# Value stage from token tiles laid out transposed, with the norm's scale taken apart

### What is the reference?

```python
def rmsnorm(x, g):
    xf = x.astype(jnp.float32)
    y = xf * lax.rsqrt(jnp.mean(xf * xf, axis=-1, keepdims=True) + RMS_EPS)
    return (y * g.astype(jnp.float32)).astype(x.dtype)
...
    h = rmsnorm(x, ln_g)
    z = h @ w_in
...
    k = rotary(k.astype(jnp.float32).reshape(B, T, RET_HEADS, RET_DIM), pos) * (RET_DIM ** -0.5)
    v = v.astype(jnp.float32).reshape(B, T, RET_HEADS, RET_DIM)
    o, s_new = retention(q, k, v, s0.astype(jnp.float32))
```

### What was edited?

The host lays every tile out transposed (`xt`: features on the partitions, tokens in the columns), so that it comes in as the matmuls read it. The transposes and the scaling of tokens before them are gone. The sum of squares of a token now runs over partitions: ScalarE squares the tile, VectorE sums the 16 blocks, and a matmul with a matrix of ones sums the partitions and puts the result on all of them.

For the former half the tile is multiplied by the gain alone; the scale is squared and multiplied into the rotary table of the former keys (once for `k`, once for `v`), by a multiplication after the stage. For the core's own 9 tiles VectorE takes the reciprocal of the root (128x128) and multiplies gain and scale in by 16 instructions of 128x128 for each tile.

The first four tiles are worked off by quarters of the contraction, as quarters of the weight blocks land. Column block 1 of the first six tiles follows, and from tile 6 on the two units of a tile stand together. The units use six PSUM banks in place of four. The loads of the second column block's weights wait for the first value unit; the key weights' loads keep their rule (slot free after the last use).

```diff
--- before.py
+++ after.py
@@ -28,10 +28,7 @@
...
 NSLOT = 4
-V_GROUPS = ((0, 6), (6, 12), (12, 17))
-V_UNITS = [(n, cb) for a, b in V_GROUPS for cb in range(2) for n in range(a, b)]
-V_NORM = [n if n < 6 else min(2 * n - 5, V_UNITS.index((n, 0)) - 1) for n in range(17)]
-V_AHEAD = [0 if n < 5 else 1 if n == 5 else V_NORM[n] - 2 for n in range(17)]
+V_UNITS = [(n, cb) for cb in range(2) for n in range(6)] + [(n, cb) for n in range(6, 17) for cb in range(2)]
 TB = [(0, 512), (512, 512), (1024, 128)]
@@ -183,7 +180,7 @@
...
 
-    k.xp, k.xprev, k.xs = din("xp", [TP, D]), din("xprev", [TP, D]), din("xs", [TS, D])
+    k.xp, k.xs, k.xt = din("xp", [TP, D]), din("xs", [TS, D]), din("xt", [17, 128, D])
     k.mem = din("mem", [NMEM, D])
@@ -222,6 +219,7 @@
...
     k.m4 = sb("m4", [128, 4], F32)
+    k.ones = sb("ones", [128, 128], F32)
     k.PS = es.enter_context(nc.psum_tensor("PS", [128, 8, 512], F32))
@@ -272,6 +270,10 @@
...
     oof = k.oo[:, :, :].rearrange("p a t -> p (a t)")
+    k.xsq = [oof[:, 0:D], mkf[:, 0:D]]
+    k.ssp = ra(16384, 1024, F32)
+    k.sso = [mkf[:, 2048 + 128 * i:2176 + 128 * i] for i in range(2)]
+    k.rso = [mkf[:, 2304 + 128 * i:2432 + 128 * i] for i in range(2)]
     k.xn2 = oof.bitcast(BF16)[:, 0:2 * D].rearrange("p (a d) -> p a d", a=2)
@@ -399,7 +401,7 @@
...
         pe.wait_ge(*S["v_nev"].at(n - 1))
-    elif n >= 2:
+    elif n >= 19:
         pe.wait_ge(*S["v_nev"].at(n - 2))
@@ -422,47 +424,63 @@
...
 
-def pe_v_unit(k, pe, idx, half):
+def pe_v_unit(k, pe, n, cb, quarter=None):
 
     S, W = k.S, k.W
-    n, cb = V_UNITS[idx]
-    if idx >= 4:
-        pe.wait_ge(*S["a_v"].at(*V_UNITS[idx - 4]))
+    idx = V_UNITS.index((n, cb))
+    if idx >= 6 and not quarter:
+        pe.wait_ge(*S["a_v"].at(*V_UNITS[idx - 6]))
     src, t0 = (k.hprevT, 128 * n) if n < 8 else (k.hT, 128 * (n - 8))
-    for kc in range(KC) if half is None else range(8 * half, 8 * half + 8):
-        ins = pe.matmul(psf(k, idx % 4), src[:, kc, t0:t0 + 128], W.tile(k.wv[cb][kc // 8])[:, kc % 8, :], start=kc == 0, stop=kc == KC - 1)
-    if half != 0:
+    for kc in range(KC) if quarter is None else range(4 * quarter, 4 * quarter + 4):
+        ins = pe.matmul(psf(k, idx % 6), src[:, kc, t0:t0 + 128], W.tile(k.wv[cb][kc // 8])[:, kc % 8, :], start=kc == 0, stop=kc == KC - 1)
+    if quarter in (None, 3):
         ins.then_inc(*S["p_v"].tick(n, cb))
+        for j in k.wv[cb]:
+            k.used[j] = ("p_v", (n, cb))
+
+
+def pe_v_sums_prev(k, pe, half):
+
+    S = k.S
+    pe.wait_ge(*S["v_x2"].at(4 * half + 3))
+    pe.matmul(psf(k, 6 + half), k.ones[:], k.ssp[:, 512 * half:512 * half + 512], start=True, stop=True).then_inc(*S["p_xs"].tick("prev", half))
+
+
+def pe_v_sums(k, pe, n):
+
+    S = k.S
+    pe.wait_ge(*S["v_x2"].at(n))
+    pe.wait_ge(*(S["a_xd"].at(n - 2) if n >= 10 else S["v_xi"].at("m", n - 8)))
+    pe.matmul(psf(k, 6 + n % 2, 128), k.ones[:], k.sso[n % 2], start=True, stop=True).then_inc(*S["p_xs"].tick(n))
...
 
-    S, W = k.S, k.W
-    for n in range(4):
-        pe_norm(k, pe, n)
-        if n == 0:
-            pe.wait_ge(*W.landed(k.wv[0][0]))
+    S = k.S
+    for m in range(4):
+        pe.wait_ge(*S["v_nev"].at(m))
+        for q in range(m):
+            pe_v_unit(k, pe, m, 0, q)
+        pe.wait_ge(*S["d_v%d" % m].at("wv", 0))
+        for n in range(m + 1):
+            pe_v_unit(k, pe, n, 0, m)
+    pe.wait_ge(*S["v_nev"].at(4))
+    pe_v_unit(k, pe, 4, 0)
+    pe.wait_ge(*S["v_on"].at("ones"))
+    pe_v_sums_prev(k, pe, 0)
+    pe.wait_ge(*S["v_nev"].at(5))
+    pe_v_unit(k, pe, 5, 0)
+    for q in range(4):
+        pe.wait_ge(*S["d_v%d" % q].at("wv", 1))
+        for n in range(6):
+            pe_v_unit(k, pe, n, 1, q)
+    pe_v_sums_prev(k, pe, 1)
+    for n in range(6, 17):
+        if n + 2 < 17:
+            pe_v_sums(k, pe, n + 2)
         pe.wait_ge(*S["v_nev"].at(n))
         pe_v_unit(k, pe, n, 0)
-    pe.wait_ge(*W.landed(k.wv[0][1]))
-    for n in range(4):
-        if n == 2:
-            pe_norm(k, pe, 4)
         pe_v_unit(k, pe, n, 1)
-    nn = 5
-    for idx, (n, cb) in enumerate(V_UNITS):
-        if idx < 4:
-            continue
-        while nn < 17 and V_NORM[nn] <= idx:
-            pe_norm(k, pe, nn)
-            nn += 1
-        for j in k.wv[cb]:
-            pe.wait_ge(*W.landed(j))
-        if cb == 0:
-            pe.wait_ge(*S["v_nev"].at(n))
-        pe_v_unit(k, pe, idx, None)
-        for j in k.wv[cb]:
-            k.used[j] = ("p_v", (n, cb))
 
@@ -1197,8 +1215,8 @@
...
     S = k.S
+    pe_v(k, pe)
     pe.wait_ge(*S["d_idb"].total())
-    pe_v(k, pe)
     pe_heads(k, pe, pe_k(k, pe))
@@ -1212,7 +1230,7 @@
...
     j, so = n % 2, 4 * (n % 2)
-    if n >= 2:
+    if n >= 19:
         act.wait_ge(*S["p_nt"].at(n - 2))
@@ -1242,16 +1260,53 @@
...
 
+def act_v_square(k, act, n):
+    S = k.S
+    act.wait_ge(*S["d_x%d" % (n % 4)].at(n))
+    if n >= 2:
+        act.wait_ge(*S["v_x2"].at(n - 2))
+    act.activation(out=k.xsq[n % 2], in_=k.xload[:, n % 4, :], func=AF.Square).then_inc(*S["a_x2"].tick(n))
+
+
+def act_v_out(k, act, n, cb):
+    S = k.S
+    act.wait_ge(*S["p_v"].at(n, cb))
+    act.activation(out=k.vtok[:, n, 512 * cb:512 * cb + 512], in_=psf(k, V_UNITS.index((n, cb)) % 6), func=AF.Copy).then_inc(*S["a_v"].tick(n, cb))
+
+
+def act_v_root(k, act, n):
+    S = k.S
+    act.wait_ge(*S["p_xs"].at(n))
+    if n >= 10:
+        act.wait_ge(*S["v_nev"].at(n - 2))
+    act.activation(out=k.rso[n % 2], in_=psf(k, 6 + n % 2, 128), func=AF.Sqrt, bias=RMS_EPS, scale=1.0 / D).then_inc(*S["a_xd"].tick(n))
+
+
 def act_v(k, act):
     S = k.S
-    nn = 0
-    for idx, (n, cb) in enumerate(V_UNITS):
-        while nn < 17 and V_AHEAD[nn] <= idx:
-            act.wait_ge(*S["d_x%d" % (nn % 4)].at(nn))
-            act_norm(k, act, nn, k.xload[:, nn % 4, :])
-            nn += 1
-        act.wait_ge(*S["p_v"].at(n, cb))
-        act.activation(out=k.vtok[:, n, 512 * cb:512 * cb + 512], in_=psf(k, idx % 4), func=AF.Copy).then_inc(*S["a_v"].tick(n, cb))
+    for n in range(4):
+        act_v_square(k, act, n)
+    for n in range(4):
+        act_v_out(k, act, n, 0)
+    for n in (4, 5):
+        act_v_square(k, act, n)
+        act_v_out(k, act, n, 0)
+    for n in (6, 7, 8):
+        act_v_square(k, act, n)
+    for n in range(6):
+        if n == 3:
+            act_v_square(k, act, 9)
+        act_v_out(k, act, n, 1)
+    act_v_root(k, act, 8)
+    act.wait_ge(*S["v_xi"].at("r", 1))
+    act.activation(out=k.stat[:, 26:28], in_=k.ssp[:, TP - 2:TP], func=AF.Sqrt).then_inc(*S["a_xh"].tick("hx"))
+    for n in range(6, 17):
+        act_v_out(k, act, n, 0)
+        if n + 4 < 17:
+            act_v_square(k, act, n + 4)
+        act_v_out(k, act, n, 1)
+        if n + 3 < 17:
+            act_v_root(k, act, n + 3)
 
@@ -1614,24 +1669,68 @@
...
 
+def dve_v_gain(k, dve, n):
+
+    S = k.S
+    dve.wait_ge(*S["d_x%d" % (n % 4)].at(n))
+    dve.tensor_tensor(out=k.hprevT[:, :, 128 * n:128 * n + 128], in0=k.xload[:, n % 4, :].rearrange("p (k t) -> p k t", k=KC),
+                      in1=k.gT[:, 0, :].unsqueeze(2).broadcast_to([128, KC, 128]), op=ALU.mult).then_inc(*S["v_nev"].tick(n))
+
+
+def dve_v_sum(k, dve, n):
+
+    S = k.S
+    dve.wait_ge(*S["a_x2"].at(n))
+    if n >= 10:
+        dve.wait_ge(*S["p_xs"].at(n - 2))
+    dst = k.ssp[:, 128 * n:128 * n + 128] if n < 8 else k.sso[n % 2]
+    dve.reduce_sum(out=dst, in_=k.xsq[n % 2].rearrange("p (k t) -> p t k", k=KC), axis=AX.X).then_inc(*S["v_x2"].tick(n))
+
+
+def dve_v_inverse(k, dve, half):
+
+    S = k.S
+    r = k.ssp[:, 512 * half:512 * half + 512]
+    dve.wait_ge(*S["p_xs"].at("prev", half))
+    dve.tensor_scalar(out=r, in0=psf(k, 6 + half), scalar1=1.0 / D, scalar2=RMS_EPS, op0=ALU.mult, op1=ALU.add).then_inc(*S["v_xi"].tick("m", half))
+    dve.wait_ge(*S["v_xi"].at("m", half))
+    dve.reciprocal(out=r, in_=r).then_inc(*S["v_xi"].tick("r", half))
+
+
+def dve_v_scale(k, dve, n):
+
+    S = k.S
+    r, x = k.rso[n % 2], k.xload[:, n % 4, :].rearrange("p (k t) -> p k t", k=KC)
+    dve.wait_ge(*S["a_xd"].at(n))
+    dve.reciprocal(out=r, in_=r).then_inc(*S["v_xr"].tick(n))
+    dve.wait_ge(*S["v_xr"].at(n))
+    for kc in range(KC):
+        ins = dve.scalar_tensor_tensor(out=k.hT[:, kc, 128 * (n - 8):128 * (n - 7)], in0=x[:, kc, :], scalar=k.gT[:, 0, kc:kc + 1],
+                                       in1=r, op0=ALU.mult, op1=ALU.mult)
+    ins.then_inc(*S["v_nev"].tick(n))
+
+
 def dve_v(k, dve):
     S = k.S
-    for n in range(17):
-        dve_norm_scale(k, dve, n, k.xload[:, n % 4, :])
-        if n == 0:
-            dve.wait_ge(*S["d_norm"].at("norm"))
-        dve_v_out(k, dve, n)
-
-
-def dve_v_out(k, dve, n):
-    S = k.S
-    if n < 8:
-        dve_norm_out(k, dve, n, k.hprevT, n, 0)
-    else:
-        dve_norm_out(k, dve, n, k.hT, n - 8, 0)
-    if n == 7:
-        dve.wait_ge(*S["v_nev"].at(7))
```

(56 more changed lines are left out.)

### What did one profiled run look like?

How to read it: one execution, slowest core, us unless ns; L and a number is a source line. 1 busy time by engine, 2 the same in 40 slices (tenths; PEclk the granted TensorE clock), 3 DMA queues, 4 the chain that set the end, 5 groups by cost and what they waited for, 6 DMA issues and landing times.

```text
span 2164.2 us, 33624 instructions; the slowest of 8 cores (2154.3 to 2164.2 us)
## 1 busy us (share of the span) xinstructions
PE 2085.8 (96%) x13264; PEld 1104.1 (51%) x13264; DVE 833.0 (38%) x1232; ACT 484.4 (22%) x963; POOL 164.8 (8%) x311
## 2 busy tenths in 40 slices
PE   5999999999999999989999999999999999999998
PEld 2444555555555466646544444444555555555543
DVE  3434677754222116242811413424051414242326
ACT  3332347661000016424510110120000000000012
POOL 0000000000000000101111111100000000100000
PEclk9999999999999999999999999999999999999999
DMA  9424148787766993999789989994476676757444
GB/s 229 163 80 81 20 78 185 176 197 175 128 103 107 199 154 59 170 167 170 134 142 165 172 143 175 155 158 79 70 136 122 120 127 111 135 100 139 87 87 175
DMA packets 61224, 290.72 MB, mean 134 GB/s; under 512 B 7184, under 2 KB 10768, under 8 KB 39440
## 3 DMA queue, kind: packets, MB, share of 16 engines
q0 software_dynamic: 44208, 226.54, 62.2%
q1 hardware_dynamic: 16864, 62.03, 8.6%
HBM read 494.48 MB, written 20.59 MB: 238 GB/s over the span
## 4 chain that ended last, share of the span: by engine, by line
PE 85%; DMA 6%; DVE 3%; issue 3%; ACT 2%; POOL 0%; DVEq 0%; ACTq 0%; POOLq 0%
PE PS L372 41%; PE PS L1191 10%; PE PS L433 6%; PE PS L421 5%; PE PS L782 5%; DMA RA<-cv 3%; PE PS L1158 3%; PE PS L906 2%; PE PS L875 2%; DMA SL<-w_xqt 2%; PE PS L1016 1%; DMA RA<-ck 1%; PE PS L712 1%; PE PS L700 1%; PE PS L843 1%
## 5 line engine op out<-in xcount | busy, mean ns | idle before, releaser
L372 PE MATMUL PS<-RH,SL 128*128 128x512 bf16 (+2 forms) x5008 | 901.5, 339 | 2.0 <-DVE RX L1724 2.0
L372 PEld LDWEIGHTS PS<-RH,SL 128*128 128x128 bf16 x5008 | 437.4, 98 | 446.9 <-issue 6.6
L1191 PE MATMUL PS<-SL,RA 128*128 128x512 bf16 x1216 | 268.2, 379 | 0.9 <-DVE Sf L1966 0.9
L2067 DVE TENSOR_TENSOR RX<-RX,PS 128x512 f32<-128x512 f32 x340 | 232.8, 688 | 92.4 <-PE PS L1191 71.8
L2007 DVE TENSOR_TENSOR RA<-MKV,PS 128x512 bf16<-128x512 f32 (+1 forms) x112 | 61.4, 598 | 508.5 <-PE PS L372 499.3
L1539 ACT ACTIVATE MKV<-PS 128x512 f32<-128x512 f32 (+1 forms) x112 | 51.9, 528 | 624.3 <-PE PS L372 612.4
L1191 PEld LDWEIGHTS PS<-SL,RA 128*128 128x128 bf16 x1216 | 117.2, 98 | 140.7 <-issue 5.0
L421 PE MATMUL PS<-RH,SL 128*128 128x512 bf16 (+2 forms) x816 | 138.7, 325 | 1.1 <-DVE RA L1765 0.6
L782 PE MATMUL PS<-SL,RA 128*128 128x512 bf16 x576 | 125.9, 379 | 0.9 <-DVE RX L1863 0.9
L421 PEld LDWEIGHTS PS<-RH,SL 128*128 128x128 bf16 x816 | 67.6, 97 | 62.9 <-issue 1.4
L782 PEld LDWEIGHTS PS<-SL,RA 128*128 128x128 bf16 x576 | 56.0, 98 | 67.1 <-issue 1.4
(11 more groups left out here) (219 smaller groups left out, 1841.9 us busy)
## 6 DMA issues: line engine op xcount, KB each, us to landing
SL<-w_in POOLq DMA_DIRECT2D x24, 1024.0 KB, 12.2
SL<-w_gate POOLq DMA_DIRECT2D x22, 1024.0 KB, 10.5
SL<-w_up POOLq DMA_DIRECT2D x22, 1024.0 KB, 10.0
SL<-w_down POOLq DMA_DIRECT2D x20, 1024.0 KB, 10.0
RA<-ck POOLq DMA_DIRECT2D x32, 512.0 KB, 14.2
RA<-cv POOLq DMA_DIRECT2D x32, 512.0 KB, 15.0
RX<-xp SPq DMA_DIRECT2D x13, 1024.0 KB, 9.2
RA<-w_gs POOLq DMA_DIRECT2D x20, 512.0 KB, 11.6
```

Source lines behind the costliest of these rows:

```text
L372: ins = pe.matmul(psf(k, b0 + i, n), w[:, kc, 128 * c:128 * c + 128], src[:, kc, t0:t0 + n], start=kc == 0, stop=kc == KC - 1)
L1191: ins = pe.matmul(psf(k, down_bank(n)), k.hid[:, g % 2, k_, 128 * t:128 * t + 128], w[:, k_, co:co + 512], start=k_ == 0, stop=k_ == 3)
L2067: dve.tensor_tensor(out=x, in0=x, in1=psf(k, b), op=ALU.add).then_inc(*S["v_dn"].tick(g, t, cb))
```

### How fast was the old version?

| what | value |
|---|---|
| median time of three runs | 2164.99 us |
| profiled execution, its time | 2165.72 us |
| its span (slowest core) | 2164.2 us |
| TensorE busy, whole span | 2085.8 us (96%) |
| value stage, TensorE: 544 matmuls (L433), 128x512 | 63.5 + 63.1 us busy |
| value stage, TensorE: 272 transposes (L406) | 20.3 us busy |
| value stage, TensorE idle ahead of L406 and L433 | 14.5 + 14.8 us |
| value stage, VectorE: copy out with the gain (L1594) | 2.29 us each, 17 times |
| value stage, VectorE: scale of a tile (L1588) | 1.29 us each, 17 times |
| value stage, ScalarE: sum of squares (L1217) | 1.90 us each, 17 times |
| DMA share of 0 to 50 us | 0.72, 0.97, 1.02, 1.00, 1.01 |
| granted clock of TensorE, 20 to 60 us | 0.92, 0.74, 0.83, 1.00 |

### What was predicted before the run?

VectorE's 8.9 us per own tile was taken to bound the value stage; the key stage starts near 163 us instead of 168.5, 5 us gained, perhaps 1 lost to the clock: 2160.5 us, between 2148 and 2170.

### Faster or slower?

New time over old: 1.0039, so close to no change.

The changed kernel takes 2174.1 us against 2165.8 us before, a ratio of 1.0039 (95% interval 1.0027 to 1.0052): 0.4% slower, clear of the noise. Measured again on another chip the ratio was 1.0034 (1.0019 to 1.0049). Times and ratios here leave out executions in which the cores of one die ran some per cent longer at a lower granted clock, which happens with either kernel.

A forecast was written before the change was run, and what follows sets the result against it.

The forecast's parts named there:

- VectorE becomes the longer part from the first own tile on: Value stage, from tile 8: VectorE needs 8.9 us per own tile against 7.1 of matmuls and sets the pace.
- The start, "about 60 us": Start of the value stage: the loads still fill about 60 us; VectorE's own-tile pace starts near 66 us.
- The end of the stage near 154 us: Value stage: first own tile ready at about 74 us, the ninth at 146, stage ends near 154.
- By TensorE alone: Value stage bounded by TensorE only: about 60 us for the start and 22 units of 3.54 us, ending near 141.
- The wait for the key weights: After the value stage: first key weights, requested near 150 us, take about 11 to 13; key stage starts near 163.
- The clock behind it: Key stage, after the pause for weights: perhaps 1 us lost to a lower clock.
- The baseline: Kernel before: value stage's last copy out at 168.5 us, key weights requested at 154.5 with four units left.
- The way to the other side: Value stage: strided sum and multiplications cost 10.5 us a tile, stage ends near 168, weights land near 175, time 2172.

### Why was the prediction wrong?

The main cause, outright: the new order of the value units lets the key weights be asked for only one unit ahead of the end of the value stage. TensorE waits 8.0 us for them, where it waited 0.8 before, and then runs its first projection at a lowered clock (9.39 us for 7.07): together 9.5 us more. The value stage itself ended only 2.5 us sooner, because VectorE set its pace and its start was late. 9.5 less 2.5 is 7.0, and the first key projection ended 6.9 us later on the slowest core (6.0 in the mean of all eight), most of the 8.3 us that were measured. With the first key block loaded early into a place of its own, the wait and the low clock vanished and the projection ended 8.2 us sooner; the time of that run, 1.0017 of the original's (0.9991 to 1.0042), does not decide by itself. With ScalarE's early squares moved forward as well, the kernel took 2165.4 us against 2177.9 of the changed one on the same chip, and was faster than the original (ratio 0.9984, interval 0.9974 to 0.9993). With the squares alone moved forward the ratio was 1.0017 (1.0006 to 1.0028), so that the early load is worth some 7 us of the time.

The prediction was 2160.5 us, 2148 to 2170, a gain of 4 to 5 us; measured were 2174.1. Point by point:

- **VectorE becomes the longer part from the first own tile on: right, by wrong terms.** It said 8.9 us for a tile; the trace has 8.84. But the sum was 3.66 us and not 2.2, the 16 multiplications 4.29 us and not 5.5, the reciprocal 0.94 and not 1.1. The mean of 0.346 us for one 128x128 multiplication is each one's own duration; 16 in a row overlap and take 0.268 each. Two errors cancelled. The price of this pace: in a kernel that leaves out 14 of the 16 blocks of squares of the own tiles the stage ended 12.2 us sooner, and it took 0.9973 of the original's time (0.9962 to 0.9985). Between the two kernels: a tile took 7.80 us before, transposes included, and takes 8.84 now, so that in this part the change lost a microsecond per tile.
- **The start, "about 60 us": the step that failed most.** The prediction took the time to which the loads fill the DMA engines for the time at which the first twelve units are done. They ended at 76.5 us. The units themselves are 42.5 us, so that the prediction left 17.5 for all else. Up to then TensorE waited 21.5 us for value weights and 5.0 for VectorE, and ran 112 matmuls in 26.99 us where the full clock gives 24.4, by 96 in 20.88 us of another run (the granted clock was 0.74 from 50 to 60 us). Its first 48 matmuls took 15.3 us where that pace gives 10.4; the granted clock reads 1.00 there, and why they were slow stays open (the kernel before had the same, 407 ns against 379 in the mean of its first 256). Part was no matter of loads: ScalarE's square of tile 4 stood behind four copies that wait for TensorE, VectorE idled 8.4 us for it, and so came late to tile 5. With those squares first the twelve units ended at 72.7 us. VectorE came to the own tiles at 81.7 us in place of 66, and that chain has no slack (from its second inverse, just ahead, to the last value matmul it is 91.0 to 91.1 us on every core, whenever it starts): all 15.7 us went through, and tile 8, the first own one, was ready at 90.5 in place of 74.
- **The end of the stage near 154 us: late by 14.7.** 16.5 from the first own tile; 4.7 less for the eight others, mostly since the last has no sum ahead of it (5.3 us in place of 9); 2.9 more from the last tile being ready to the end. There the matmuls with ones, placed ahead of a tile's units, hold TensorE for a sum it does not yet need: moved behind the first unit they gave back 2 us, so this is a side cost. By TensorE alone the prediction had 141 us for this end, but its own terms, 60 and 22 units of 3.54, make 138; nothing was built on it.
- **The wait for the key weights: mechanism right, size nearly so.** It said 11 to 13 us from request to use; it was 10.9, and the wait 8.0 where its times give 9. The clock behind it cost 2.3 us, where 1 was allowed.
- **The baseline was misread.** The rows of the original kernel ended at 168 us, and the copy at 167.90 was taken for the last of the value stage. It was the last but one: the key stage began at 172.1, not at 168.5, and the weights had been asked for with five units left, not four. Read rightly, the same sum would have given a gain of 8 to 9 us, further from the result. So a part of the miss is hidden by this error, which is luck: of the 12.8 us between a gain of 4.5 and a loss of 8.3, the end of the stage gives 14.7, the wait 1 less, the clock 1.3 and the baseline 3.6 less, 11.4 in all; where the rest goes is not shown.
- **The way to the other side** put the whole cost into VectorE's pace, at 10.5 us a tile, and gave 2172. The time was close to that, but by a later start, not by that pace.

A sum over 16 blocks of 128 tokens reads one word every 512 bytes. The Trainium skill ("SBUF — State Buffer", Door 1: The DMA port swizzle) states that an access which crosses to a new 16-byte line pays a penalty. The full sums agree in direction: 3.66 us for 2048 elements. Read in a row in the kernel before, 128 elements took 0.28 us, 512 (out of PSUM) took 0.69 and 1024 took 1.21, which gives an estimate of 2.3 us for 2048. But by the same rows 256 elements would take an estimated 0.41 us, and the sum over 2 blocks, with the same step, took 0.42, which shows no such price. What makes the full sum slow stays open; it was not tried further.

### What carries over to other kernels?

When units are reordered, look at which of them is the last to read each buffer: that sets when the next stage's loads can start, and a wait of 8 us with its low clock can outweigh a shorter stage. Work taken off the busiest engine lands on another one; count the period of each engine per tile (after the change 8.84 us for VectorE, and for TensorE 7.13, as measured in the kernel that leaves out most of the sums, where it never waited in this part) and the time at which the slower one can begin, for a chain without slack passes every microsecond of a late start. Read the rows of a stage beyond its end before they serve as a baseline.

### What did the runs show of the hardware?

- VectorE's sum along a view with a step of 512 bytes took 3.66 us for 128x2048 and 0.42 us for 128x256; sums of elements in a row took 0.28 us for 128x128, 0.69 for 128x512 (out of PSUM) and 1.21 for 128x1024.
- VectorE's reciprocal of 128x512 took 3.35 us and of 128x128 0.94 us; one column took 0.16 us.
- Independent 128x128 multiplications of VectorE follow each other every 0.268 us, though each lasts 0.344 us in its row.
- After 8.0 us without work TensorE's next 32 matmuls took 9.39 us for 7.07, with a granted clock of 0.50 up to 181 us and 1.00 from 182.
- TensorE's first four matmuls of 128x512 took 1.86 us and its first 48 took 15.3, against 0.22 us each later on, while the granted clock of these stretches reads 1.00.
